# An output projection in seven half-size products instead of eight

## The diff under test

The output projection is cut into blocks: `merged` into four (even and odd chunks of its 1024 columns, first and second half of the tokens), `w_out` into four quarters (even and odd row chunks, left and right columns). The result's four corners come from seven products of half the size in every direction, each with one slab (4 x 128 rows by 512 columns) and two tiles of tokens: 7 x 2 tiles x 4 chunks x 3 = 168 products of 512 columns. Forms 0, 1 and 6 use `merged` itself, forms 2 to 5 sums of its blocks; forms 0, 1 and 4 use quarters of `w_out` as they are, forms 2, 3, 5 and 6 sums of quarters.

- The four sums of weight quarters are made in DRAM (`woSums`): GpSimd issues four copies at the head of the second attention block and seven adding transfers ahead of its pairs 1, 2 and 3, with a wait for the transfers before. SyncE loads the third slab only after all eleven.
- The four sums of `merged` blocks are made on VectorE in place, pair by pair of chunks, and split like `merged` itself (`merged_sums`, `merged_sums_split`, `merged_sum_low`).
- The seven results are put together on ScalarE (two copies out of PSUM) and VectorE (six sums). The rows are squared after that, from SBUF.
- All seven slabs are split in two pieces, the third in four. The memory rows are turned after forms 1 and 3.

The core of the diff:

```diff
+        mgSH = at("merged_sums_high", [P, KD, T], 48, F32R)
+        mgSL = at("merged_sums_low", [P, KD, T], 112, F32R)
+        woX = [at(f"wo_sum{i}", [P, 2, T], 128 + 4 * i) for i in range(2)]
...
-        for n in range(2):
-            for kk in range(2):
-                row_slab(("wo", n, kk), rows("w_out"), n, kk)
+        w_out = rows("w_out")
+        woSums = nc.dram_tensor("wo_weight_sums", (4, P, 4, T), F32, kind="Internal").ap()
+
+        def wo_quarter(k, n):
+
+            return w_out[:, k:KD:2, n * T:(n + 1) * T]
+
+        for i, src in enumerate((wo_quarter(0, 0), wo_quarter(1, 0), woSums[0], woSums[1], wo_quarter(1, 1), woSums[2], woSums[3])):
+            slab(("wo", i), [(src, lambda t: wide(t, 4, T))])
...
-        row_products(("wo",))
+        for i in range(FORMS):
+            product(("wo", i), "A" if i in (0, 2) else "V", slab_at["wo", i])
...
             for s in range(slab_at["cw", 0, 0], FIRST_UP):
+                if s == slab_at["wo", 2]:
+                    sp.wait_ge(wo_summed, 176)
                 load(s)
...
-            row_projection(("wo",), (mgH, mgL), lambda k: pe.wait_ge(merged_ready, k // 2 + 1), turn_memory)
+            def wo_free(i):
...
+            def wo_pairs(i, t, pairs):
+
+                s = slab_at["wo", i]
+                high, low = wide(wh[s % 2], 4, T), wide(wl[s % 2], 4, T)
+                rowsH, rowsL = (mgSH, mgSL) if 2 <= i < 6 else (mgH, mgL)
+                odd, half = ((0, 0), (1, 0), (1, 1), (0, 0), (1, 0), (0, 1), (1, 1))[i]
+                c = slice(half * 2 * P + t * P, half * 2 * P + (t + 1) * P)
+                for q in pairs:
+                    if q == 0 and t == 0:
+                        wo_free(i)
+                    if t == 0 and q * pieces_of[s] % 4 == 0:
+                        slab_half(s, q * pieces_of[s] // 4)
+                    if t == 0 and i == 0:
+                        pe.wait_ge(merged_ready, q + 1)
+                    if t == 0 and i == 2:
+                        pe.wait_ge(merged_sums_low, q + 1)
+                    mm = blocks3(wo_pair(i)[:, t, :], (rowsH[:, 2 * q + odd, c], rowsL[:, 2 * q + odd, c]),
+                                 (high[:, q, :], low[:, q, :]), q == 0, q == 3)
+                if q == 3 and t == 1:
+                    mm.then_inc(product_ready, 1)
+
+            for pairs in (range(3), range(3, 4)):
+                for i in range(2):
+                    for t in range(2):
+                        wo_pairs(i, t, pairs)
+            turn_memory(0)
+            for i in range(2, FORMS):
+                for t in range(2):
+                    wo_pairs(i, t, range(4))
+                if i == 3:
+                    turn_memory(1)
...
-                    free_rows(("wo",), n)
+                    pe.wait_ge(taken["V"], taken_count[product_at["wo", (5, 3)[n]]])
...
                     if b == 2 and n:
                         merged_split(n - 1)
+                    if b == 2 and n == GROUPS - 1:
+                        for q in range(n):
+                            merged_sums_split(q)
...
+            def merged_sums_split(q):
+                act.wait_ge(merged_summed, q + 1)
+                copy(mgSH[:, 2 * q:2 * q + 2, :], merged[:, 2 * q:2 * q + 2, :]).then_inc(merged_sums_high, 1)
...
             merged_split(GROUPS - 1)
+            merged_sums_split(GROUPS - 1)
             act.wait_ge(mem_loaded, 16)
...
+            def wo_square(i, n, t):
+                act.wait_ge(taken["V"], taken_count[product_at["wo", i]])
+                row_square(0, n, t, wo_corner(n, t))
+
+            for i in range(FORMS):
+                high(slab_at["wo", i] + 2)
+                if i in (0, 2):
+                    ready(("wo", i))
+                    copy(woX[i // 2][:, :, :], wo_pair(i)).then_inc(taken["A"], 1)
+                if i in (1, 3):
+                    mem_split(i // 2)
+                if i == 1:
+                    for t in range(2):
+                        wo_square(1, 0, t)
+                if i == 4:
+                    for t in range(2):
+                        wo_square(4, 1, t)
+                if i == 5:
+                    for t in range(2, NT):
+                        wo_square(5, 1, t)
+            for t in range(2, NT):
+                wo_square(6, 0, t)
...
+            def merged_sums(q):
+                dve.wait_ge(merged_ready, q + 1)
+                a11, a21 = (merged[:, 2 * q, h * 2 * P:(h + 1) * 2 * P] for h in range(2))
+                a12, a22 = (merged[:, 2 * q + 1, h * 2 * P:(h + 1) * 2 * P] for h in range(2))
+                link(V.tensor_tensor(a22, a21, a22, ALU.subtract))
+                link(V.tensor_tensor(a21, a21, a11, ALU.subtract))
+                link(V.tensor_tensor(a11, a11, a22, ALU.subtract))
+                V.tensor_tensor(a12, a11, a12, ALU.subtract).then_inc(merged_summed, 1)
+
+            def merged_sum_low(q):
+                dve.wait_ge(merged_sums_high, q + 1)
+                c = slice(2 * q, 2 * q + 2)
+                V.tensor_tensor(mgSL[:, c, :], merged[:, c, :], mgSH[:, c, :].bitcast(F32), ALU.subtract).then_inc(merged_sums_low, 1)
...
             merged_low(GROUPS - 1)
+            merged_sums(GROUPS - 1)
+            merged_sum_low(GROUPS - 1)
...
+            def wo_gain(n, t):
+                dve.wait_ge(row_squared[0], row_rank(("wo",), n, t) + 1)
+                y = wo_corner(n, t)
+                V.tensor_tensor(y, y, gainPost[0][:, n * T:(n + 1) * T], ALU.mult).then_inc(wo_scaled, 1)
+
+            def wo_form(i):
+                low(slab_at["wo", i] + 2)
+                ready(("wo", i))
+
+            half = [slice(0, T), slice(T, D)]
+            X1, X2 = (t[:, :, :] for t in woX)
+            wo_form(0)
+            wo_form(1)
+            dve.wait_ge(taken["A"], taken_count[product_at["wo", 0]])
+            V.tensor_tensor(yN[:, 0:2, half[0]], wo_pair(1), X1, ALU.add).then_inc(taken["V"], 1)
             mem_low(0)
+            wo_form(2)
             dve.wait_ge(gains_loaded, 48)
             dve.wait_ge(x2_loaded, 16)
-            for t in range(NT):
-                row_evict(0, ("wo",), 0, t)
-            low(slab_at["wo", 0, 1] + 2)
+            for t in range(2):
+                wo_gain(0, t)
+            wo_form(3)
+            V.tensor_tensor(X1, wo_pair(3), X1, ALU.subtract).then_inc(taken["V"], 1)
+            dve.wait_ge(taken["V"], taken_count[product_at["wo", 3]])
+            dve.wait_ge(taken["A"], taken_count[product_at["wo", 2]])
+            link(V.tensor_tensor(X2, X2, X1, ALU.add))
             mem_low(1)
-            low(slab_at["wo", 1, 0] + 2)
-            for t in range(NT):
-                row_evict(0, ("wo",), 1, t)
+            wo_form(4)
+            V.tensor_tensor(yN[:, 0:2, half[1]], X2, wo_pair(4), ALU.subtract).then_inc(taken["V"], 1)
+            wo_form(5)
+            link(V.tensor_tensor(X1, X1, wo_pair(5), ALU.add))
+            V.tensor_tensor(yN[:, 2:4, half[1]], X2, wo_pair(5), ALU.add).then_inc(taken["V"], 1)
+            for t in range(2):
+                wo_gain(1, t)
                 row_sum(0, t)
-            low(slab_at["wo", 1, 1] + 2)
+            wo_form(6)
+            V.tensor_tensor(yN[:, 2:4, half[0]], wo_pair(6), X1, ALU.subtract).then_inc(taken["V"], 1)
+            for t in range(2, NT):
+                wo_gain(1, t)
+            for t in range(2, NT):
+                wo_gain(0, t)
+                row_sum(0, t)
+            dve.wait_ge(wo_scaled, 2 * NT)
...
+            def sum_wo(j, k, n, add=True):
+                if add:
+                    pool.dma_start(woSums[j], wo_quarter(k, n), accum_op=ALU.add).then_inc(wo_summed, 16)
+                else:
+                    pool.dma_start(woSums[j], wo_quarter(k, n)).then_inc(wo_summed, 16)
+
+            for j, k, n in ((0, 0, 0), (1, 0, 0), (2, 0, 1), (3, 0, 0)):
+                sum_wo(j, k, n, False)
             pool.wait_ge(selection_ready, NT - 1)
             for p in range(4):
+                if p == 1:
+                    pool.wait_ge(wo_summed, 64)
+                    for j, k, n in ((0, 0, 1), (1, 0, 1), (2, 1, 1), (3, 0, 1)):
+                        sum_wo(j, k, n)
+                elif p == 2:
+                    pool.wait_ge(wo_summed, 128)
+                    for j, k, n in ((1, 1, 1), (3, 1, 1)):
+                        sum_wo(j, k, n)
+                elif p == 3:
+                    pool.wait_ge(wo_summed, 160)
+                    sum_wo(3, 1, 0)
```

More of the change, by code:

```diff
@@ L375, in layer @@
         halved |= {slab_at[name, 1, n] for name in ("bg", "bp") for n in range(1, GROUPS)}
-        halved |= {slab_at[name] for name in (("lat", 0), ("nq", 0), ("kk", 0), ("vv", 0), ("cq", 0), ("wo", 0, 0),
+        halved |= {slab_at[name] for name in (("lat", 0), ("nq", 0), ("kk", 0), ("vv", 0), ("cq", 0), *(("wo", i) for i in range(7)),
                                               ("up", 0), ("up", 1), ("up", 4), ("up", 8), ("up", 12))}
@@ L1286, in free_rows @@
```

(37 more changed lines are left out.)

36 lines of the change are left out of this document (13 added, 23 removed).

## The computation

```python
merged = (gates[:, :, 0] * (o_a @ w_branch[l, 0]) +
          gates[:, :, 1] * (o_b @ w_branch[l, 1]) +
          gates[:, :, 2] * (o_c @ w_branch[l, 2]))
x = x + rmsnorm(merged @ w_out[l], g[NORM_POST_MIX])
h = rmsnorm(x, g[NORM_PRE_CROSS])
m = rmsnorm(mem, g[NORM_MEM])
x = x + rmsnorm(cross_attn(h, m, cross_wq[l], cross_wkv[l], cross_wo[l]), g[NORM_POST_CROSS])
```

## The kernel as it stood

| | |
|---|---|
| median of 3 runs | 1434.44 us (1434.42 to 1434.48) |
| profiled execution | 1434.28 us, its span 1432.5 us |
| TensorE busy | 1421.0 us (99%) |
| VectorE busy | 771.7 us (54%) |
| ScalarE busy | 617.5 us (43%) |
| GpSimd busy | 82.8 us (6%) |
| granted TensorE clock, mean | 0.999 |
| transfers | 160.42 MB, 112 GB/s on average |

### Profiler output for the unedited kernel

The page is one execution under the profiler, slowest core; times in us unless marked ns, Lnnn a source line. Parts: engine busy times, 40 slices in busy tenths (PEclk is TensorE's granted clock), DMA queues, the critical chain, the costliest instruction groups (busy, mean ns, idle before and its releaser), DMA issues.

```text
span 1432.5 us, 17397 instructions
## 1 busy us (share of the span) xinstructions
PE 1421.0 (99%) x7066; PEld 1156.6 (81%) x7066; DVE 771.7 (54%) x1326; ACT 617.5 (43%) x1013; POOL 82.8 (6%) x69
## 2 busy tenths in 40 slices
PE   9999999999999999999999999999999999999998
PEld 8867778887888888886777788887779888888886
DVE  6577857855243364465355244573355645656545
ACT  4455541225234343355346324453343654535342
POOL 0000000022120001000000110000000101001000
PEclk9999999999999999999999999999999999999999
DMA  6210223222322244541110424253123995768511
GB/s 202 64 46 32 74 89 117 89 88 75 102 65 82 70 145 150 176 132 45 31 59 30 162 88 147 90 176 103 59 89 127 244 239 139 197 172 184 168 74 59
DMA packets 127938, 160.42 MB, mean 112 GB/s; under 512 B 7365, under 2 KB 98754, under 8 KB 127603
## 3 DMA queue, kind: packets, MB, share of 16 engines
q1 hardware_dynamic: 117088, 133.51, 29.0%
q0 software_dynamic: 10624, 25.73, 8.3%
q10 hardware_dynamic: 146, 0.07, 0.0%
HBM read 155.06 MB, written 4.24 MB: 111 GB/s over the span
## 4 chain that ended last, share of the span: by engine, by line
PE 98%; DVE 1%; ACT 1%; issue 0%; DMA 0%; DVEq 0%; ACTq 0%
PE dense L809 24%; PE dense L811 24%; PE dense L810 24%; PE score L955 4%; PE score L972 3%; PE turned L972 3%; PE turned L955 2%; PE turned L965 1%; PE score L965 1%; PE score L809 1%; PE score L811 1%; PE score L810 1%; PE turned L811 1%; PE turned L809 1%; PE turned L810 1%; PE score L1126 1%
## 5 line engine op out<-in xcount | busy, mean ns | idle before, releaser
L809 PE MATMUL dense<-hidden_high,weight_high 128*128 128x512 f32 (+1 forms) x840 | 327.1, 389 | 0.0
L811 PE MATMUL dense<-hidden_high,weight_low 128*128 128x512 f32 (+1 forms) x840 | 320.7, 382 | 0.0
L810 PE MATMUL dense<-hidden_low,weight_high 128*128 128x512 f32 (+1 forms) x840 | 320.4, 381 | 0.0
L1495 ACT ACTIVATE weight_high<-raw 128x1024 fp32r<-128x1024 f32 (+5 forms) x178 | 211.9, 1227 | 218.5 <-PE dense L811 194.0
L2014 DVE TENSOR_TENSOR weight_low<-raw,weight_high 128x2048 fp32r<-128x2048 f32 (+2 forms) x78 | 158.9, 2046 | 192.5 <-ACT weight_high L1495 192.4
L811 PEld LDWEIGHTS dense<-hidden_high,weight_low 128*128 128x128 f32 x840 | 157.9, 188 | 30.8
L810 PEld LDWEIGHTS dense<-hidden_low,weight_high 128*128 128x128 f32 x840 | 158.2, 188 | 29.2 <-issue 0.5
L809 PEld LDWEIGHTS dense<-hidden_high,weight_high 128*128 128x128 f32 x840 | 158.1, 188 | 29.0 <-issue 0.5
L2009 DVE TENSOR_TENSOR weight_low<-raw,weight_high 128x1024 fp32r<-128x1024 f32 (+1 forms) x98 | 104.3, 1113 | 91.6 <-ACT weight_high L1495 91.6
L809 PE MATMUL dense<-weight_high,hidden_high 128*128 128x256 f32 (+1 forms) x288 | 82.0, 285 | 0.1
L811 PE MATMUL dense<-weight_high,hidden_low 128*128 128x256 f32 (+1 forms) x288 | 81.2, 282 | 0.0
(11 more groups left out here) (379 smaller groups left out, 2501.0 us busy)
## 6 DMA issues: line engine op xcount, KB each, us to landing
raw<-in_w_in SPq DMA_DIRECT2D x33, 1024.0 KB, 5.3
raw<-in_mlp_w SPq DMA_DIRECT2D x23, 1024.0 KB, 5.6
raw<-in_w_branch SPq DMA_DIRECT2D x12, 1024.0 KB, 5.3
down_raw<-in_mlp_w SPq DMA_DIRECT2D x12, 1024.0 KB, 6.1
raw<-in_mlp_w POOLq DMA_DIRECT2D x9, 1024.0 KB, 8.6
raw<-in_nsa_cmp_w SPq DMA_DIRECT2D x8, 1024.0 KB, 5.4
raw<-in_cross_wkv SPq DMA_DIRECT2D x8, 1024.0 KB, 5.2
down_raw<-in_mlp_w POOLq DMA_DIRECT2D x6, 1024.0 KB, 12.1
```

The costliest lines, as they stand in the source:

```text
L809: pe.matmul(out_ap, ah, bh, start=first, stop=False)
L810: pe.matmul(out_ap, ah, bl, start=False, stop=False)
L811: return pe.matmul(out_ap, al, bh, start=False, stop=last)
L1495: return nc.scalar.activation(dst, src, ACT.Copy, scale=scale)
```

## Expected

TensorE's matrix products were taken to bound the kernel. -5.45 + 4.7 + 1.7 + 0.8 = +1.75, with +1.5 for the clock +3.25 on 1434.28, plus 0.16 for the median: 1437.7 us, range 1434.0 to 1442.0.

## On the chip

About level: a run takes 0.19% more time than it did.

The changed kernel takes 1437.01 us (median of 16 runs, 1436.43 to 1438.28) beside 1434.38 us before (16 runs, 1434.10 to 1434.68): a ratio of 1.0019 (95% interval 1.0012 to 1.0026). The interval lies above 1, so the change is slower, by 2.6 us. The prediction was 1437.7; the border that it set for slower, 0.2% or 2.9 us, is not reached. The profiled execution took 1437.96 us, its span is 1436.1. So the profile shows one of the longer executions, 0.95 us above the median.

What follows compares the result with a forecast made beforehand.

Steps and rivals of the forecast that it cites:

- What bounds the kernel: Whole kernel: TensorE, busy 1421.0 of 1432.5 us, sets the end; products removed gain at once, waits lose at once.
- -5.45 for 24 products: Output projection: 168 products instead of 192, each saved one worth 0.227 us, -5.45 us in all.
- The sums in the merge, 0: Third branch's merge: VectorE's added sums and low halves fit its idle time ahead of the last gating product, 0 us.
- The memory rows, +4.7: After two forms: rows scaled only at 890.6; TensorE waits 0.7 at the second slab, 3.9 at their turning, +4.7 us.
- The seven slabs, 0: Inside the projection's forms: slabs are loaded and split before TensorE wants them, 1.3 us of room, 0 us.
- The first cross key, +1.7: Behind the projection: TensorE, free at 919.4, waits until 921.1 for VectorE to give back the sixth form's bank, +1.7 us.
- Behind it, +0.8: After the first cross key: TensorE waits 0.35 at the third key and 0.45 at the cross values' second slab, +0.8 us.
- The clock, +1.5: Pause at the memory rows: clock falls to 0.5, slowing the turning and the third form's first products, +1.5 us (0 to 4.5).
- The transfers, 0: Eleven 1 MB DRAM transfers issued by GpSimd: they land before their results or the strips behind them are needed, 0 us.
- the bound of 21: Four adds in DRAM in a row: up to 21 us each was allowed before GpSimd would be late with strips.
- the signs that were named: Profile signs of being right, including memory rows' turning near 890.6, clock at 0.5, first cross key 1 to 3 us later.

Runs made afterwards that it cites:

- e1: Changed kernel with the memory rows' norm moved ahead of the last pair's sum halves on ScalarE and VectorE: 1432.05 us, ratio to before 0.9984.
- e2: Changed kernel with VectorE taking the sixth form out of its bank before splitting the first cross key's slab: 1435.22 us, ratio to before 1.0007.
- e3: Changed kernel with both reorderings, memory rows' norm earlier and sixth form taken before the key's split: 1430.43 us, ratio to before 0.9973.
- e6: Kernel of e3 with 24 unused products put back ahead of the second form's last ones: 1435.03 us, ratio to before 1.0006.
- e8: Kernel of e3 with the third form's slab split first and the last pair's branch sum on VectorE instead of GpSimd: 1429.38 us, ratio to before 0.9965.
- e4: Changed kernel with 36 unused identity turnings ahead of the memory rows' turning, so TensorE works while waiting: 1435.30 us, ratio to before 1.0006.
- e5: Kernel before, plus only the eleven DRAM transfers, sums unused, and a SyncE wait for the last: 1434.40 us, ratio to before 1.0002.

## Afterwards

### Why the prediction was right, and where a size was off

- *What bounds the kernel.* Right. Every wait that was put on TensorE or taken from it came out in the time (e1, e2, e3, e6, e8).
- *-5.45 for 24 products.* Right: e6 shows 5.43 where they stand, and e8, with 0.23 of waits left in the stage (0.39 from start to start), keeps 4.95 of it in the median.
- *The sums in the merge, 0.* Right up to the last gating: it starts at 875.33, with the stage's first product as late as it (0.15 each).
- *The memory rows, +4.7.* Right, as a mechanism and in size. From start to start the wait at the second slab is 0.53, with a slow restart of 0.11 behind it, and that at the turning 4.01: 4.65 in all, with scaled rows at 890.64 against 890.6. Every step of the chain is within 0.2, most of that from the later start. Only the wait at the second slab stood elsewhere: its first half was there in time (no wait after 18 products), and TensorE waited after 24 for the second half, which VectorE ended at 881.04.
- *The seven slabs, 0.* Right: no wait for a transfer or a slab inside the forms of the changed kernel. It holds with the third form at 891.35 (e4) and later; when that is put earlier by e1 (888.32), 0.57 comes up ahead of it.
- *The first cross key, +1.7.* The mechanism was right (e2), the term was too large: 1.17 from start to start, and 1.19 with the clock held. There TensorE is free at 919.58 (919.35 + 0.227) and goes on at 920.77, where the forecast had 919.4 and 921.1. The steps from the fifth form's end on were put 0.3 too long in all, and TensorE is free 0.2 later.
- *Behind it, +0.8.* Mis-sized: 0.43 between the cross key and the third turning of the hidden rows, and e3 shows 0.45 for the same.
- *The clock, +1.5.* The fall came as forecast; the size was right in part by luck. The 1.5 was taken from 1.9 to 3.4, less 0.75 that was to go into the wait at the cross key. Nothing went into it (1.01 with the slow clock, 1.03 with it held, see e4), so that step was wrong. The clock cost 1.7 in the median by e4. In the profiled execution it is more: the first cross key is 3.13 late against the stage's start (3.28 - 0.15); -5.45 + 4.65 + 1.17 leaves 2.76 for the slow turning and the slow products behind it.
- *The transfers, 0.* Right by e5. An add took 7.5 us in a row of four, not the 12 that I took from the adds into SBUF, and the bound of 21 was far off.

The forecast's sum was 0.7 above the median. The key was too large by 0.5 and what is behind it by 0.4, and the clock too small by 0.2, which makes 0.7. Of the signs that were named, one missed: the first cross key came 3.28 later, not 1 to 3. The prediction also thought a time above its border of 1437.3 a little more likely (0.51) than one within it (0.44); the median, 1437.01, lies within.

### What to carry to other kernels

When TensorE is busy for 99% of the span, a saving in products is only as good as the order of the engines that feed it: look, on each of them, for work that is wanted late standing ahead of work that is wanted soon, and for banks that are given back behind a split. Here three moved calls, one on ScalarE and two on VectorE, turned +2.6 us into -4.0, without a change in the arithmetic. The wait of 3.85 us was to be priced with the clock behind it (1.7 more in the median), and the add on GpSimd was dear less by itself than by what it did to VectorE beside it (4.56 instead of 2.35 us for two halves).

### What was not expected of the hardware

After two pauses of the same length (3.85 and 3.81) the clock fell at different times: in the changed kernel at about 889.5, 2.7 us after the last product's end (886.45 + 0.39 = 886.84), in e2 not before 890, at least 3.3 us after it (886.34 + 0.39 = 886.73). The low level lasted until 896.3 in the one and not past 894 in the other. The times of the changed kernel spread over 1.85 us, those of the kernel before over 0.58 and of e1, which has no such pause, over 0.67. The longer runs of the changed kernel are those with the lower mean granted clock: 0.998 in eight runs (1436.43 to 1437.28), 0.997 in six (1436.63 to 1438.04), 0.996 in two (1437.96 and 1438.28). The Trainium skill, "TensorE: Matmul & The Clock Gate", section "Part 1: The HAM clock gate", says of the change to the fast clock that its point varies from run to run. The rows above, from two kernels, agree; they show it for the fall as well. With the clock held (e4) a spread of 1.15 remains, most of it one run (1436.09), and e5 and e6 have such a run too (1436.39, 1439.13); their cause was not looked for.

A transfer of 1 MB within DRAM landed 13.7 us after its issue (median of the four copies and seven adds), while four adds in a row took 7.5 us each: they overlap. Issuing an add takes GpSimd 1.2 us (4.75 / 4).
